# Recurrent heads with tokens on the partitions, in an explicit order, with paired attention and column-grouped gates

### What is the reference?

```python
# recurrent heads, one step of m, C, n per token (the kernel uses the parallel form over all 512 tokens)
gates = qkv @ w_gates + b_gates            # input and forget gate of each head
lf = log_sigmoid(fg)
m_t = max(lf_t + m_{t-1}, ig_t)
C_t = exp(lf_t + m_{t-1} - m_t) * C_{t-1} + exp(ig_t - m_t) * k_t v_t^T    # n_t: the same without v
h_t = (q_t C_t) / max(|q_t . n_t|, exp(-m_t))
h_m = sigmoid(z) * group_layer_norm(h, 4 heads, g_mh)                       # mean and variance over 256
a   = silu(group_layer_norm(causal_depthwise_conv(a, w_dw, 31 taps), 8 groups))
y   = concatenate([h_m, a]) @ w_out
# windowed attention: per head, 64 queries of a grid row, 8x16 neighbours and 256 context keys
p = softmax(concatenate([q k_win / 8 + bias, q k_ctx / 8]))
o = p_nb v_win + p_ctx v_ctx
```

### What was edited?

The value product of a head is turned: the weights `p_t` of 128 keys by 128 tokens are the stationary operand, and v, with a column of ones added, streams as 257 columns. So ten matmuls per head give h with tokens on the partitions and, in column 256, the row sum. Mean and variance come from VectorE's `bn_stats`; denominator, eps and scale are columns of 128x1; eight transposes turn the result back. The order of the mixer's steps is written out, with eight of `w_out`'s steps in it. The gate product puts each head's eight outputs (of 32 columns) on its own 32 columns of the array. Attention takes two heads at a time, in the two halves of the array's rows (scores) or columns (values), alternating, in 32 work items; `g_b` runs tile by tile, 24 steps ahead of the items, 24 between them, and 16 behind. In the diff the waiting code of ScalarE and GpSimd and the old round robin are left out.

```diff
@@ -38,6 +38,7 @@
 RPB_W = 64
 SLOT = 2048
 NB = ROWS * K_COLS
+PAIR = (slice(0, A_DIM), slice(A_DIM, 2 * A_DIM))
 RAW, HL, PIECE = 4, 2, 1024
 LN_EXP = "natural_log_exp_and_others"
...
+def mixer_order():
+
+
+    order = [("taps", 3)]
+
+    def add(what, i, *steps):
+        order.extend((what, i, step) for step in steps)
+
+    def norms(step, *tiles):
+        for i in tiles:
+            add("norm", i, step)
+
+    norms(0, 0, 1)
+    add("head", 0, 2)
+    norms(1, 0, 1)
+    order.append(("taps", 3))
+    norms(0, 2, 3)
+    add("head", 0, 3)
+    add("head", 1, 1, 2)
+    norms(2, 0, 1)
+    norms(1, 2, 3)
+    add("head", 0, 4)
+    add("head", 2, 0)
+    add("head", 0, 5)
+    norms(0, 4, 5)
+    add("head", 1, 3)
+    add("head", 2, 1, 2)
+    norms(2, 2, 3)
+    norms(1, 4, 5)
+    add("head", 1, 4)
+    add("head", 3, 0)
+    add("head", 1, 5)
+    norms(0, 6, 7)
+    add("head", 2, 3)
+    add("head", 3, 1, 2)
+    norms(2, 4, 5)
+    norms(1, 6, 7)
+    add("head", 2, 4, 5)
+    add("head", 3, 3)
+    norms(2, 6, 7)
+    order.append(("out", 8))
+    add("head", 3, 4, 5)
     return order
...
@@ -727,8 +713,6 @@
                     at3 = [banks.take(("scores", l, hd, b), (p_done, (l, hd, 3))) for b in range(3)]
                     parts = [at3[b][:, c0:c0 + T - j * P] for j, (b, c0) in
                              enumerate(((0, 0), (1, 0), (2, 0), (1, T - P)))]
-                    for b in range(3):
-                        banks.open.pop(("scores", l, hd, b))
                     for j in range(N_CH):
                         for m in range(2):
                             for s in range(2):
@@ -742,36 +726,26 @@
                     pe.wait_ge(*rows_ready.at(l, "negm"))
                     pe.e.matmul(ps[:, :], sel, row_negm[:, :], start=True, stop=True).then_inc(
                         banks.close(("negm", l, hd)), 1)
+                    for b in range(3):
+                        banks.release(("scores", l, hd, b))
                 elif step == 3:
-                    ps = banks.take(("den", l, hd), (den_abs, (l, hd)))
-                    for j in range(N_CH):
-                        pe.wait_ge(*p_done.at(l, hd, j))
-                        m = pe.e.matmul(ps[:, j * P:], ones[:, :], pt[j][:, :], start=j == 0, stop=j == N_CH - 1)
-                    m.then_inc(banks.close(("den", l, hd)), 1)
-                    ps = banks.take(("em", l, hd), (den_step, (l, hd, "max")))
-                    pe.wait_ge(*em_ready.at(l))
-                    pe.e.matmul(ps[:, :], sel, row_em[:, :], start=True, stop=True).then_inc(
-                        banks.close(("em", l, hd)), 1)
+                    pe.wait_ge(*v_ones.at(l, r))
                     for jj in range(2):
                         pe.wait_ge(*v_turned.at(l, hd, jj))
+                    for i in range(N_CH):
+                        ps = banks.take(("hv", l, hd, i), (y_normed, (l, hd, i)))
+                        for j in range(i + 1):
+                            pe.wait_ge(*p_done.at(l, hd, j))
+                            m = pe.e.matmul(ps[:, 0:HEAD_D + 1], pt[j][:, (i - j) * P:(i - j + 1) * P], v_t[:, j, :],
+                                            start=j == 0, stop=j == i)
+                        m.then_inc(banks.close(("hv", l, hd, i)), 1)
+                elif step == 4:
                     for m in range(2):
-                        ps = banks.take(("h", l, hd, m), (hm_raw, (l, hd, m)))
-                        for j in range(N_CH):
-                            mv = pe.e.matmul(ps[:, j * P:], v_t[:, j, m * P:(m + 1) * P], pt[j][:, :], start=j == 0,
-                                             stop=j == N_CH - 1)
-                        mv.then_inc(banks.close(("h", l, hd, m)), 1)
-                elif step == 4:
-                    ps = banks.take(("h_mean", l, hd), (hm_mid, (l, hd, 1)))
-                    for m in range(2):
-                        pe.wait_ge(*hm_raw.at(l, hd, m))
-                        mm = pe.e.matmul(ps[:, :], ones[:, :], qkv[0, hd, m][:, :], start=m == 0, stop=m == 1)
-                    mm.then_inc(banks.close(("h_mean", l, hd)), 1)
-                else:
-                    ps = banks.take(("h_var", l, hd), (hm_ln, (l, hd)))
-                    for m in range(2):
-                        pe.wait_ge(*hm_sq_done.at(l, hd, m))
-                        mm = pe.e.matmul(ps[:, :], ones[:, :], hm_sq2[r][m][:, :], start=m == 0, stop=m == 1)
-                    mm.then_inc(banks.close(("h_var", l, hd)), 1)
+                        ps = banks.take(("h_t", l, hd, m), (hm_gated, (l, hd, m)))
+                        for i in range(N_CH):
+                            pe.wait_ge(*y_normed.at(l, hd, i))
+                            mt = pe.e.transpose(ps[:, i * P:(i + 1) * P], y_t2[r][:, i, m * P:(m + 1) * P], ident[:, :])
+                        mt.then_inc(banks.close(("h_t", l, hd, m)), 1)
...
@@ -827,8 +801,8 @@
                     for m in range(2):
                         for hd in range(HEADS):
                             pe.wait_ge(*(qkv_act if m else qkv_dve).at(l, s, hd, m))
-                            mm = pe.e.matmul(ps[0:8, :], wg[:, 2 * s + m, 8 * hd:8 * hd + 8], qkv[s, hd, m][:, :],
-                                             start=(s, m, hd) == (0, 0, 0), stop=(s, m, hd) == (2, 1, HEADS - 1))
+                            mm = pe.e.matmul(ps[32 * hd:32 * hd + 32, :], wg[:, 2 * s + m, :], qkv[s, hd, m][:, :],
+                                             start=(s, m) == (0, 0), stop=(s, m) == (2, 1))
                 mm.then_inc(banks.close(bank), 1)
...
@@ -837,8 +811,12 @@
                 head(l, 0, 0)
                 ps = banks.take(("forget", l), (row_step, (l, "min")))
                 pe.wait_ge(*gates_ready.at(l))
-                pe.e.matmul(ps[0:4, :], ident[0:8, 4:8], g8[:, :], start=True, stop=True).then_inc(
+                pe.wait_ge(*consts.at("gate_sel"))
+                pe.e.matmul(ps[0:4, :], gate_sel[:, HEADS:], gates_sb[:, :], start=True, stop=True).then_inc(
                     banks.close(("forget", l)), 1)
+                ps = banks.take(("input", l), (row_step, (l, "c")))
+                pe.e.matmul(ps[0:4, :], gate_sel[:, 0:HEADS], gates_sb[:, :], start=True, stop=True).then_inc(
+                    banks.close(("input", l)), 1)
...
@@ -890,42 +874,66 @@
...
+            def attention_scores(u):
+                e2, i = work[u]
+                ps = [banks.take(("scores2", u, t), (p_e, (u, t, 1))) for t in range(2)]
                 pe.wait_ge(*roped.at("q2", e2))
                 pe.wait_ge(*roped.at("k2", e2))
                 pe.wait_ge(*kc_ready.at(e2 // 2))
-                pe.e.matmul(ps[:, 0:NB], qv, kv, start=True, stop=True)
-                pe.e.matmul(ps[:, NB:], qv, kc[part, e2, :], start=True, stop=True).then_inc(
-                    banks.close(("scores2", n)), 1)
-
-            def attention_turn(n):
-                ps = banks.take(("turn", n), (p_turned, (n,)))
-                pe.wait_ge(*p_norm.at(n))
+                kv = k2[e2][:, :].rearrange("p (r c) -> p r c", r=ROWS)[:, :, K_START[i]:K_START[i] + K_COLS]
+                for t, part in enumerate(PAIR):
+                    pe.e.matmul(ps[t][:, 0:NB], q2[e2][part, i * P:(i + 1) * P], kv[part], start=True, stop=True)
+                for t, part in enumerate(PAIR):
+                    pe.e.matmul(ps[t][:, NB:], q2[e2][part, i * P:(i + 1) * P], kc[part, e2, :], start=True,
+                                stop=True).then_inc(banks.close(("scores2", u, t)), 1)
+
+            def attention_turn(u):
+                for t in range(2):
+                    ps = banks.take(("turn", u, t), (p_turned, (u, t)))
+                    pe.wait_ge(*p_norm.at(u, t))
+                    for k in range(4):
+                        m = pe.e.transpose(ps[:, k * P:(k + 1) * P], pr[2 * (u % 3) + t][:, k * P:(k + 1) * P],
+                                           ident[:, :])
+                    m.then_inc(banks.close(("turn", u, t)), 1)
+
+            def attention_values(u):
+                e2, i = work[u]
+                bank = ("attn", e2)
+                ps = banks.take(bank, (attn_out, (e2,))) if i == 0 else banks.of[bank]
+                for t in range(2):
+                    pe.wait_ge(*p_turned.at(u, t))
                 for k in range(4):
-                    m = pe.e.transpose(ps[:, k * P:(k + 1) * P], pr[n % 3][:, k * P:(k + 1) * P], ident[:, :])
-                m.then_inc(banks.close(("turn", n)), 1)
-
-            def attention_values(n):
-                hd, i = work[n]
-                part = slice(A_DIM * (hd % 2), A_DIM * (hd % 2) + A_DIM)
-                bank = ("attn", hd)
-                ps = banks.take(bank, (attn_out, (hd,))) if i == 0 else banks.of[bank]
-                pe.wait_ge(*p_turned.at(n))
-                col = slice(A_DIM * hd, A_DIM * hd + A_DIM)
-                for k in range(4):
-                    vk = vw[:, 2 * i + k, col] if k < 2 else vc[:, k - 2, col]
```

(201 more changed lines are left out.)

247 lines of the change are left out of this document (133 added, 114 removed).

### What did one profiled run look like?

One profiled execution on the slowest core, in us unless ns is written; L12 is line 12 of the kernel. 1 busy time (PEld: TensorE's weight loads), 2 busy tenths in 40 slices (PEclk: granted clock), 3 DMA queues, 4 the chain that ended last, 5 costly groups with the idle time before them and its releaser, 6 DMA issues.

```text
span 2790.7 us, 28425 instructions
## 1 busy us (share of the span) xinstructions
PE 2509.1 (90%) x10929; PEld 1896.7 (68%) x10929; DVE 1398.6 (50%) x2194; ACT 996.8 (36%) x1583; POOL 1100.5 (39%) x592
## 2 busy tenths in 40 slices
PE   5988868979999899887898898996999999999997
PEld 2767435747888677744575677784787667888886
DVE  4899954576556339994406543314211557203322
ACT  2224446243323333534534232324222445422233
POOL 1436532533444535642353343453433211444443
PEclk8999989979999999988998899998999999999998
DMA  6522100625566232210032243332222110243331
GB/s 204 182 87 83 57 15 1 217 70 181 183 196 194 91 107 83 79 64 1 16 121 91 91 141 125 118 99 83 61 61 78 27 30 10 91 128 99 91 106 46
DMA packets 157975, 265.70 MB, mean 95 GB/s; under 512 B 27793, under 2 KB 35473, under 8 KB 157841
## 3 DMA queue, kind: packets, MB, share of 16 engines
q1 hardware_dynamic: 149488, 249.53, 28.7%
q10 hardware_dynamic: 8352, 14.35, 1.5%
HBM read 255.46 MB, written 8.39 MB: 95 GB/s over the span
## 4 chain that ended last, share of the span: by engine, by line
PE 69%; DVE 20%; ACT 5%; issue 2%; DMA 2%; POOL 2%; SPq 0%; DVEq 0%; ACTq 0%
PE bank L627 20%; PE bank L628 19%; PE bank L629 19%; DVE bank L1830 7%; PE bank L923 2%; PE bank L736 2%; DVE acc L1860 2%; DVE gemv_acc L1680 1%; PE bank L903 1%; PE bank L911 1%; DMA w_raw<-in_w_ada 1%; DVE y L1747 1%; DVE den L1769 1%; PE bank L904 1%; DVE acc L1857 1%
## 5 line engine op out<-in xcount | busy, mean ns | idle before, releaser
L2212 POOL TENSOR_TENSOR w_lo<-w_raw,w_hi 128x1024 fp32r<-128x1024 f32 x344 | 820.1, 2406 | 1095.2 <-ACT w_hi L1081 1094.6
L627 PE MATMUL bank<-h_hi,w_lo 128*128 128x512 f32 x1728 | 703.1, 407 | 74.0 <-DVE h_lo L1722 22.2
L628 PE MATMUL bank<-h_lo,w_hi 128*128 128x512 f32 x1728 | 687.0, 398 | 0.0
L629 PE MATMUL bank<-h_hi,w_hi 128*128 128x512 f32 x1728 | 685.1, 396 | 0.0
L1081 ACT ACTIVATE w_hi<-w_raw 128x1024 fp32r<-128x1024 f32 x344 | 344.1, 1041 | 877.7 <-PE bank L629 661.1
L627 PEld LDWEIGHTS bank<-h_hi,w_lo 128*128 128x128 f32 x1728 | 332.1, 192 | 168.3 <-issue 83.2
L629 PEld LDWEIGHTS bank<-h_hi,w_hi 128*128 128x128 f32 x1728 | 333.0, 193 | 72.4
L628 PEld LDWEIGHTS bank<-h_lo,w_hi 128*128 128x128 f32 x1728 | 333.7, 193 | 68.1 <-issue 3.1
L1830 DVE SCALAR_TENSOR_TENSOR bank<-a_pad,params,bank 128x512 f32<-128x512 f32 x406 | 276.6, 749 | 2.1
L627 PE MATMUL bank<-f_hi,w_lo 128*128 128x512 f32 x512 | 203.0, 397 | 4.4 <-DVE f_lo L1948 1.9
L628 PE MATMUL bank<-f_lo,w_hi 128*128 128x512 f32 x512 | 201.6, 394 | 0.0
(11 more groups left out here) (295 smaller groups left out, 3651.9 us busy)
## 6 DMA issues: line engine op xcount, KB each, us to landing
w_raw<-in_w_in SPq DMA_DIRECT2D x144, 512.0 KB, 3.7
w_raw<-in_w_ff SPq DMA_DIRECT2D x128, 512.0 KB, 4.2
w_raw<-in_w_ada SPq DMA_DIRECT2D x96, 512.0 KB, 4.5
w_raw<-in_w_out SPq DMA_DIRECT2D x32, 512.0 KB, 3.9
w_raw<-in_w_mod SPq DMA_DIRECT2D x24, 512.0 KB, 5.5
x_spill<-x_all ACTq DMA_DIRECT2D x3, 2048.0 KB, 9.1
x_old<-x_spill ACTq DMA_DIRECT2D x2, 2048.0 KB, 11.0
w_raw<-in_w_out_attn SPq DMA_DIRECT2D x8, 512.0 KB, 3.6
```

Source lines behind the costliest of these rows:

```text
L627: pe.e.matmul(ps, w_lo[t][:, c0:c0 + P], hi, start=first, stop=False, skip_group_check=True)
L628: pe.e.matmul(ps, w_hi[t][:, c0:c0 + P], lo, start=False, stop=False, skip_group_check=True)
L629: return pe.e.matmul(ps, w_hi[t][:, c0:c0 + P], hi, start=False, stop=last, skip_group_check=True)
L2212: pool.e.tensor_tensor(w_lo[t][:, place], raw[s][:, 0:size], w_hi[t][:, place].bitcast(F32), ALU.subtract).then_inc(raw_free[s], 1)
```

### How fast was the old version?

| what | us |
|---|---|
| median of three runs | 2792.39 (2790.54 to 2800.6) |
| the profiled execution's own time | 2792.14 |
| its span | 2790.7 |
| TensorE busy in the span | 2509.1 (90%) |
| VectorE busy | 1398.6 (50%) |
| ScalarE busy | 996.8 (36%) |
| GpSimd busy | 1100.5 (39%) |
| from 1250 to 1300 us (heads of the second layer): TensorE, VectorE, ScalarE busy of 50 us, granted clock | 40.74, 26.69, 18.36, 0.87 |
| from 1300 to 1350 us | 38.74, 23.77, 28.59, 0.86 |
| from 2200 to 2250 us (attention): the same | 49.52, 28.49, 23.46, 1.00 |
| from 2300 to 2350 us | 49.83, 35.40, 27.82, 1.00 |

### What happened to the run time?

The edit saved 3.1% of the run time.

The changed kernel takes 2707.95 us (median of four runs, 2703.3 to 2714.89) against 2793.06 us of the kernel before (median of four runs): a ratio of 0.9693, with a 95% interval of 0.9664 to 0.9721, or 85 us less. The forecast was 2726 us, in a range of 2690 to 2768. The profiled execution took 2709.37 us, with a span of 2708.1 us.

A forecast was written before the change was run, and what follows sets the result against it. The prediction took TensorE to pace attention, with VectorE limiting it after pairing, and chains of dependent steps to set the head stages. Its terms were 2792 - 42 (attention) - 24 (heads) = 2726 us, range 2690 to 2768.

The forecast's parts named there:

- its term of 42 us: Attention stage: pairing matmuls on array halves, with VectorE then limiting and 16 filler steps moved behind, was counted as 42 us saved.
- 83 us for full overlap: Attention scores and values, 165.4 us on half the array: 83 us would go if paired matmuls overlapped entirely.
- VectorE, with 140 us, limit the stage: Attention: about 140 us of unchanged VectorE work for 64 items would become the limit of a stage of some 217 us.
- filler steps worth 19 us: Attention: 16 filler steps, priced at 1.17 us each, were moved behind the stage.
- the step that failed: Head stages of the mixer layers: a saving of 12 us a layer, 24 us in all.
- from 120 to 93 us: Head stage of each mixer layer, last tap to last norm: claimed to shrink from 120 us to 93 us.
- 13 steps of `w_out`: Head stage of each layer: about 13 fewer `w_out` steps would stand in it, 15 us coming back behind it.
- The 30 us that were to come back: Behind the head stages: `w_out` steps no longer held inside would return 15 us per layer.
- a chain of dependent steps: Head stage of each mixer layer: said to run on chains of dependent steps, 120 us with TensorE 78 to 81% busy.
- VectorE's reciprocals of 3.35 us, and the mean and variance products: Head stage: work the change removes, with four 128x512 reciprocals per layer at 3.35 us each.
- The gates: nothing, as forecast: Gate product: becomes shorter, but scores wait for the convolution's banks and VectorE's taps run back to back, so nothing was counted.

### Why the prediction came out right, and what in it was wrong

**The main cause.** The kernel went from 2793.06 to 2707.95 us. The largest single part is that two heads' score and value matmuls run at the same time in the two halves of the array. Their busy time fell from 165.4 to 85.8 us and the attention stage from 218.2 to 148.8 us. With the pairs kept, but the matmuls on opposite halves kept apart in the queue, busy time went back to 163.6 us, the stage to 209.5 us and the kernel to 2771.3 us. The second part is the recurrent heads, 51.5 us in two layers. Against both stand 38.9 us that came back around attention.

The Trainium skill says in "TensorEngine Tiling (Array Packing)", under Key Properties, that "Tiles operate independently", with loads and matmuls of different tiles in parallel. Under Theoretical Speedup of the same page the Trainium skill gives up to two times for a small dimension of 64 and up to four for 32. This case's trace agrees: 165.4 to 85.8 us is a factor of 1.93, and the gate product of a layer, 20.8 us from first start to end before and 5.3 us after, one of 3.9.

**Attention: the mechanism was right, its term of 42 us mis-sized.** The prediction saw TensorE setting the pace of a stage of some 217 us and took 83 us for full overlap. Then it let VectorE, with 140 us, limit the stage, and moved filler steps worth 19 us behind it. These figures give 217 - 140 - 19 = 58 us; why 42 were counted is not on record. Measured, the stage gave 69.4 us, 11 us of them for the 16 steps that left it, and 19.5 us came back behind it, 49.9 us net. VectorE did not become the limit: in the 149.5 us from 2123 to 2272.5 us it was busy 107.9 us and TensorE 126.8 us, and of TensorE's 22.7 us of idle time only 9.5 us ended with VectorE's work. VectorE's work was not unchanged either, 133.5 us in the stage before: the 16 copies of the result became eight, 5.5 us instead of 11.0, and the rest of the fall is spread over its other groups. The 19.5 us behind the stage fit the 19 us forecast by chance: the 16 steps cost 11 us, since a step costs 0.69 us and not 1.17, 6.5 us are a wait for the next product's weights, and the other 2 us fit the first matmuls behind that wait, 0.43 us apart instead of 0.23.

**The step that was missing: 19.4 us in front of attention.** The change also turned `g_b` from block order to tile order. Before, TensorE filled the time until the first bias tables with 16 steps from the one block that was ready; a tile needs both blocks, and GpSimd split the second only after six biases that wait for the tables of two heads, so TensorE stood idle for 19.0 us, after 3.8 us before. That is 15.2 of the 19.4 us; about 1 us more went into the 24 steps behind the wait and 3 us into the products ahead of it, whose cause is open. With GpSimd splitting the second block ahead of the biases the wait was 4.6 us, the stretch up to the first score 699.9 instead of 716.9 us, and the kernel took 2697.57 us, 10.4 us less. The prediction named the filler steps only by their number and never asked when their first weights are there. With 69.4 - 19.5 - 19.4 the second block gave 30.5 us, not 42.

**The heads: the step that failed, 24 us forecast and 51.5 us measured.** The prediction let the stage from the last tap to the last norm shrink from 120 to 93 us in each layer, 54 us in both, and then gave 15 us a layer back for 13 steps of `w_out` that the stage would no longer hold.

- *The 30 us that were to come back were never there.* Up to the end of the last matmul of heads and norms the layers took 124.8 and 123.0 us before, 94.0 and 101.4 us after: 52.4 us less. Behind it 0.9 us came back in both layers together, since nearly as many steps of `w_out` stand ahead of that mark as before (seven after, eight before). How the 13 were counted is not on record. The window from 1240 to 1385 us in the trace of before shows 21 steps, but 13 of them start only with or behind the last norm.
- *A filler step was priced by the mean time of its records.* Three records of 0.39 us were added up to 1.17 us. Records of one engine overlap, and their starts are 0.23 us apart, so a step at full clock costs 0.69 us: even 13 steps would have been 9 us.
- *The size of the shorter stage came out, 52.4 us against 54, but not for the reasons named.* The prediction read a chain of dependent steps and named VectorE's reciprocals of 3.35 us, and the mean and variance products. With eight reciprocals put back the kernel took 6.9 us more (not clear of the noise; the two stages grew by 8.2 us in the trace), not the 26.7 us that they last; how much they cost in the old kernel was not tried. What fell is mostly TensorE's own work: up to that mark its busy time went from 197.2 to 158.5 us, 38.7 of the 52.4 us. In the second layer the value product, the row sum, the mean, the variance and the broadcast of exp(-m) took 18.3 + 9.5 + 7.2 + 7.3 + 4.5 = 46.8 us before; the product with 257 columns and the transposes take 24.0 + 4.1 = 28.1 us. The mean and variance are 14.5 us of that; the row sum and the broadcast, 14.0 us, were in no term of the prediction. With the new head kept and the old order of the steps put back 36.9 us of the gain stayed, so the form of the head gave most of it and the written-out order 14.6 us. That the fewer products are the cause within the form is read from busy time, not tried by itself. Part of the fall may go with the granted clock, which rose from 0.87 to 0.92 in the first layer and fell from 0.88 to 0.85 in the second, and the second gained less (21.6 against 30.8 us). TensorE was busy for 80% of these parts before and 81% after.

**The gates: nothing, as forecast.** The gate product got 31 us shorter over both layers. Made head by head, so that it took 15.8 instead of 5.3 us in a layer, it left the kernel at 2707.97 us (one run): the stage behind it starts when VectorE's taps end.

The forecast was 18 us too high, and that it was so close is in part luck. In the trace the heads gave 27.5 us more than forecast and attention with its filler 7.9 us more, and the wait in front of it, which no term held, took 19.4 us of that away; the other 2 us lie in the other stretches and in the spread of the runs.

### What carries over to other kernels?

Before a matmul that fills half the array is shortened, look for one of another head that fills the other half and put it next to it in the queue: the overlap is the gain, and fewer, larger items alone gave little here. Price a step that is moved by the distance between starts, not by the mean time of its records, and count only the steps between the two marks that the forecast uses. And when a filler's order changes, ask for its first step which weights it needs, and what stands ahead of them on the engine that prepares them.

### What did the runs show of the hardware that was not expected?

The halves need not strictly alternate. With two score matmuls of one half followed by two of the other, the four took 1.08 us, as alternating (1.06). With four value matmuls followed by four of the other half they took 1.51 us, where alternating ones took 1.03: the last two of the first half ran beside the first two of the second. And six gate matmuls per group of columns, four groups in a row, took 15.8 us instead of 20.8 us one after another, which is 5.0 us less, or 1.7 us, two matmuls of 0.87 us, at each of the three borders. In all three cases TensorE took up work of another part of the array past two fp32 matmuls that stood ahead of it in the queue, and in the latter two not past more.
